# A two-layer encoder: conversions, residual loads and two evacuations put in another order around the end of attention and the end of the recurrence

## The chip, the cores and the metric

The kernel runs on one core of a Trainium2 chip. The metric is the device time of one execution in microseconds (us), start to end; less is better. Before the change three runs gave a median of 2369.04 us (2369.02 to 2370.54).

Names used below: PE or TensorE is the matrix engine, ACT is ScalarE, DVE is VectorE, POOL is GpSimd, SP is the engine whose queue issues nearly every transfer (DMA).

## The reference

Two layers over x (2048 positions, width 1024), each with a mixer, a gate and a post-norm. What matters here:

```python
# layer 0: forgetting attention, 16 heads of 64
s = q_t . k_s / 8 + cum[q] - cum[k];  p = softmax(causal(s));  o = p @ v
h = (o * silu(gate)) @ w_out
x = layer_norm(ALPHA * x + h) * g + b
# layer 1: u, gate = x @ w_in;  u = causal conv over 4 positions
r = sigmoid(u @ w_a + b_a);  i = sigmoid(u @ w_i + b_i)      # four blocks of 256
a = exp(-8 * r * softplus(-lam));  h = a*h_prev + sqrt(1 - a*a) * (i*u)
x = layer_norm(ALPHA * x + (h * silu(gate)) @ w_out) * g + b
```

Every product of the kernel is made of three matmuls on 32-bit operands: high by high, high by low and low by high. So each matmul operand exists as a high half, which ACT writes (a conversion by copying), and a low half, which DVE writes as the difference.

## The kernel before

The order on every engine is written out by hand; each engine runs its own list in order and waits on semaphores. The stages are: input projection of attention (to about 316 us), attention (to 1542.8 us), the first output projection with residual and norm, called the first merge here, with the transposes of its rows beside it (to about 1731 us), the second input projection together with the recurrence (to about 2171 us), and the second merge.

**Attention** (`attend`) goes over 8 pairs of heads. A pair has 32 steps, one for each block of 128 queries of its two heads. In a step PE makes scores (L832, L833), DVE takes them from PSUM and finds the least (L1009, L1006), ACT takes the exponential (L927), PE transposes (L846), ACT writes the high half of the transposed block (L937), DVE the low half (L1017), and PE multiplies by the values (L866). ACT's loop is `step(it, s, begun)`; after 32 steps of the last pair come six more, s = 32 to 37, that only drain what is open. A group is 256 queries of a head; there are 128. For each group ACT moves the sum out of PSUM (`move`, L952, or L955 and L956 for the last four), POOL adds and gates it (L791 to L808), and SP stores y (`store_y`, L731). The last four groups are gated by DVE instead (`finish`, L1042 to L1050), at the end of attention's list on DVE. They need `at_scale`, which SP loads in L724.

**The hook `beside(s)`** lets the next stage put work among attention's last steps. In the last pair ACT's and DVE's loops call it after each of the 32 steps. `weights_high(0, c)` on ACT (L1704, 128x1024) and `weights_low(0, c)` on DVE (L1826) convert block c of the first merge's weights; there are eight blocks. Blocks 0 to 3 are done in steps 28 to 31, blocks 4 to 7 behind attention.

**The first merge** starts with four row tiles at once: for each c from 0 to 7, PE runs 24 matmuls of L1586, six for each of tiles 0 to 3, and waits for m_split at c + 1 (the low half of weight block c) and for y_first, which covers two blocks of y. Block 7 of y is the last that attention stores, and block 6 shares its semaphore. Tiles 4 to 15 follow with 48 matmuls each. DVE takes a tile in `add_rows` (L1835 adds the residual, L1839 to L1843 the statistics), ACT takes a root (L1708), DVE ends it in `norm_rows` (L1849, L1851), POOL scales and shifts (L1565, L1567), SP stores the row (L1370) and loads the residual that is four rows on into the same buffer (L1362), once the store has landed. After tile 4 PE transposes the parameters (L1674, which waits for the sums of rows 0 to 3), then rows of the result (`turn`, L1625). DVE copies the parameters out (L1982) after it has summed row 4, and turn(1) waits for that copy.

**The end of the recurrence.** Steps 0 to 15 of the recurrence each evacuate projection tiles on ACT (`evacuate`, L1720) and take a root (`root`, L1757). The two need different function tables, so each switch has an ACT_TABLE_LOAD. In step 14 ACT does tile 60, root(13), tile 61, tile 62; then tile 63. The second merge's first tile reuses a PSUM bank and waits until tiles 60 and 61 are evacuated.

## Time and profile before

| what | value |
|---|---|
| median of three runs | 2369.04 us |
| profiled execution: time | 2364.96 us |
| profiled execution: span | 2363.2 us |
| granted TensorE clock, mean | 0.998 |
| PE busy | 2335.7 us, 99% |
| DVE busy | 1345.6 us, 57% |
| ACT busy | 1059.3 us, 45% |
| POOL busy | 618.4 us, 26% |

The span is the stretch from the first to the last instruction of the profiled execution; 1.8 us of its time lie around it. Times of rows are from the start of that span. A bracket at the end of a timeline row is the idle time ahead of the instruction and what ended it.

### The profile page before, as it was taken

To read this page: it belongs to the slowest core of one execution; us is meant where nothing else is said; L and a number is where in the kernel's file an instruction comes from. 1 tells how busy PE (TensorE), PEld (TensorE's weight loads), DVE (VectorE), ACT (ScalarE), POOL (GpSimd) and SP (SyncE) were. 2 spreads that over 40 slices of the span, in tenths; PEclk is the share of its full clock that TensorE was granted. 3 is DMA by queue.
4 is the path that set the end of the run, shared out by engine and by line. 5 is a ranking of instruction groups with operands and counts; after the bars stand their busy time and mean duration, and the time that the engine had idled before them with its cause. 6 is when DMAs were issued, how large, how long until landed. Compare 5 with 4: busy or idle time off the path is not lost. (4 is left out here: it accounts for less than half of the span.)

```text
span 2363.2 us, 36651 instructions
## 1 busy us (share of the span) xinstructions
PE 2335.7 (99%) x13373; PEld 2021.9 (86%) x13373; DVE 1345.6 (57%) x2772; ACT 1059.3 (45%) x1936; POOL 618.4 (26%) x718
## 2 busy tenths in 40 slices
PE   9999999999999999999999999999999999999998
PEld 7888889999887999989999899877888888887887
DVE  4221121241014998999889998836535565667733
ACT  3111111221114887878878788712024565657300
POOL 0000000000000456645666555525420000000354
PEclk9999999999999999999999999999999999999999
DMA  6444443342126455566555665385623353449572
GB/s 210 140 124 116 125 117 107 110 134 97 67 79 165 113 132 125 137 148 161 130 128 132 153 153 137 96 267 158 205 94 126 116 165 127 139 136 308 192 243 94
DMA packets 231227, 336.92 MB, mean 143 GB/s; under 512 B 19452, under 2 KB 154684, under 8 KB 225228
## 3 DMA queue, kind: packets, MB, share of 16 engines
q1 hardware_dynamic: 230536, 334.05, 49.6%
q8 instruction: 107, 1.75, 0.3%
q0 software_dynamic: 512, 0.53, 0.1%
q14 instruction: 72, 0.59, 0.1%
HBM read 199.89 MB, written 126.48 MB: 138 GB/s over the span
## 5 line engine op out<-in xcount | busy, mean ns | idle before, releaser
L937 ACT ACTIVATE at_ph<-at_tps 128x512 fp32r<-128x512 f32 (+3 forms) x640 | 310.8, 533 | 153.3 <-PE at_ops L866 106.6
L1017 DVE TENSOR_TENSOR at_pl<-at_tps,at_ph 128x512 fp32r<-128x512 f32 (+3 forms) x640 | 371.5, 603 | 14.1 <-ACT at_ph L937 14.0
L846 PE MATMUL at_tps<-ident,at_probs 128*128 128x128 f32 x2176 | 329.9, 274 | 1.6 <-DVE at_pl L1017 1.2
L380 ACT ACTIVATE pa_stg<-pa_ps 128x512 fp32r<-128x512 f32 (+1 forms) x120 | 71.7, 598 | 575.4 <-PE pa_ps L272 569.5
L866 PE MATMUL at_ops<-at_ph,at_val 128*128 128x256 f32 (+1 forms) x1152 | 326.0, 303 | 1.7 <-DVE at_pl L1017 1.7
L927 ACT ACTIVATE at_probs<-at_probs,at_least 128x128 f32<-128x128 f32 (+15 forms) x256 | 308.1, 1203 | 0.0
L272 PE MATMUL pa_ps<-pa_xh,pa_wh 128*128 128x512 f32 x760 | 298.8, 393 | 0.0
L866 PE MATMUL at_ops<-at_pl,at_val 128*128 128x256 f32 (+1 forms) x1152 | 298.1, 282 | 0.0
L272 PE MATMUL pa_ps<-pa_xh,pa_wl 128*128 128x512 f32 x760 | 297.3, 391 | 0.0
L272 PE MATMUL pa_ps<-pa_xl,pa_wh 128*128 128x512 f32 x760 | 296.9, 391 | 0.0
L846 PEld LDWEIGHTS at_tps<-ident,at_probs 128*128 128x128 f32 x2176 | 254.7, 141 | 34.1 <-DVE at_pl L1017 11.0
L832 PE MATMUL at_sps<-at_k,at_q 128*128 128x512 f32 (+3 forms) x640 | 261.1, 410 | 4.0 <-DVE at_probs L1009 3.2
L833 PE MATMUL at_sps<-at_k,at_q 68*128 68x512 f32 (+3 forms) x640 | 235.9, 369 | 0.0
L866 PEld LDWEIGHTS at_ops<-at_ph,at_val 128*128 128x128 f32 x1152 | 219.0, 190 | 16.5 <-DVE at_pl L1017 6.2
L866 PEld LDWEIGHTS at_ops<-at_pl,at_val 128*128 128x128 f32 x1152 | 220.1, 191 | 8.6
L1640 PE MATMUL re_banks<-re_xh,re_wh 128*128 128x512 f32 x512 | 200.0, 391 | 0.0
L1640 PE MATMUL re_banks<-re_xh,re_wl 128*128 128x512 f32 x512 | 199.4, 389 | 0.0
L1640 PE MATMUL re_banks<-re_xl,re_wh 128*128 128x512 f32 x512 | 199.2, 389 | 0.0
L791 POOL TENSOR_TENSOR at_att<-at_att,at_low_sum 64x256 f32<-64x256 f32 x128 | 93.8, 734 | 325.7 <-DMA at_low_sum<-at_att 310.6
L272 PEld LDWEIGHTS pa_ps<-pa_xh,pa_wl 128*128 128x128 f32 x760 | 142.6, 188 | 32.2
L272 PEld LDWEIGHTS pa_ps<-pa_xl,pa_wh 128*128 128x128 f32 x760 | 142.8, 188 | 30.7
L272 PEld LDWEIGHTS pa_ps<-pa_xh,pa_wh 128*128 128x128 f32 x760 | 142.8, 188 | 30.7
(204 smaller groups left out, 4503.7 us busy)
## 6 DMA issues: line engine op xcount, KB each, us to landing
at_q<-q_halves SPq DMA_DIRECT2D x45, 512.0 KB
at_k<-k_halves SPq DMA_DIRECT2D x45, 512.0 KB
q_halves<-pa_stg SPq DMA_DIRECT2D x32, 512.0 KB, 3.8
k_halves<-pa_stg SPq DMA_DIRECT2D x32, 512.0 KB, 3.7
v_halves<-pa_stg SPq DMA_DIRECT2D x32, 512.0 KB, 3.1
y_gated<-re_work SPq DMA_DIRECT2D x32, 512.0 KB, 2.9
at_val<-v_halves SPq DMA_DIRECT2D x15, 1024.0 KB, 7.4
pa_wst<-in_attn_w_in SPq DMA_DIRECT2D x14, 1024.0 KB, 7.1
```

Source lines behind the costliest of these rows:

```text
L272: mm = nc.tensor.matmul(out, lhs[p](c), rhs[q](c), start=(c == 0 and k == 0), stop=(c == KC - 1 and k == 2))
L380: nc.scalar.activation(out, source(kind, s), func, scale=scale).then_inc(evac_h, 1)
L791: nc.gpsimd.tensor_tensor(high_, high_, low_sum[:, n % FOLDS, :], ALU.add)\
L832: nc.tensor.matmul(out, q1[hp][:, i * P:(i + 1) * P], k1[hp][:, keys], start=True, stop=False)
L833: nc.tensor.matmul(out, q2[hp][0:K, i * P:(i + 1) * P], k2[hp][0:K, keys], start=False, stop=True)\
L846: mm = nc.tensor.transpose(tps[c % TB][:, k, :], probs[s % ROWS][:, t0:t0 + P], ident[:, :])
L866: mm = nc.tensor.matmul(ops[b][:, 0, c0:GW], val[hp][:, kt, :], t[b][:, kt, c0:GW], start=(kt == 0 and t is ph), stop=(kt == KT - 1 and t ...
L927: nc.scalar.activation(probs[s % ROWS][:, 0:w], probs[s % ROWS][:, 0:w], ACT.Exp, bias=least[:, s % ROWS, n_chunks[s] - 1:n_chunks[s]], sc ...
L937: nc.scalar.activation(ph[g % 2][:, j * PB:j * PB + n, i % 2 * P:(i % 2 + 1) * P], tps[c % TB][:, 0:n, :], ACT.Copy).then_inc(high_out, 1)
L1017: nc.vector.tensor_tensor(pl[g % 2][at], tps[c % TB][:, 0:n, :], raw(ph[g % 2][at]), ALU.subtract)\
L1640: mm = nc.tensor.matmul(psum(t), wt[:, b, k, :], chunk(xt, c)[:, k, :], start=(k == 0 and m == 0), stop=(k == KC - 1 and m == 2))
```

## The change

Five things stand in another place; what is computed is the same, by the same instructions.

1. `beside(s)` is no longer called after the last pair's 32 steps but after each of the six draining steps. At s = 36 it converts weight blocks 0, 1 and 2 (FIRST = 3) in a row; blocks 3 to 7 follow behind attention. That holds for ACT and for DVE.
2. SP loads the first four residuals not ahead of the last four y stores but behind the load of y block 7.
3. Behind that, SP's order of loads is new: residuals 0 and 1, y columns 2, residuals 2 and 3, gain and shift, parameters, y columns 3. Y columns 4 and 5 come in the row loop behind residuals 4 and 5, and the first strip of the next layer's weights behind residual 6.
4. DVE's `add_rows` is cut into `sum_rows` and `row_stats`. For rows 0 to 3 the sum of row n + 1 comes ahead of the norm of row n.
5. In step 14 of the recurrence ACT evacuates tiles 60 and 61, then takes root(13).

```diff
@@ attend: scalar(act, beside), and the same in vector(dve, beside)
             for it in range(1, PAIRS):
                 for s in range(STEPS):
                     step(it, s, True)
-                    if it == PAIRS - 1:
-                        beside(s)
             for s in range(STEPS, STEPS + 3 + TURN_LAG):
                 step(PAIRS - 1, s, False)
+                beside(s)
...
+    FIRST = 3
@@ recur: sync
-                    for m in range(RING):
-                        load_residual(0, m)
             at_sync(sp, behind)
             at["stored"](sp, GROUPS - 1)
             load_first_y(KC - 1)
+            for m in range(2):
+                load_residual(0, m)
+            load_y(0, 2)
+            for m in range(2, RING):
+                load_residual(0, m)
             load_gain(0)
-            for j in range(2, 4):
-                load_y(0, j)
...
-            load_strip(0)
-            for j in range(4, 6):
-                load_y(0, j)
+            load_y(0, 3)
             for n in range(ST - RING):
                 store_rows(0, n)
...
                 load_residual(0, n + RING)
+                if n < 2:
+                    load_y(0, n + 4)
+                if n == 2:
+                    load_strip(0)
@@ recur: scalar (vector alike, with weights_low)
             def beside(s):
-                if s >= 2 * ST - 4:
-                    weights_high(0, s - 2 * ST + 4)
+                if s == 2 * ST + 4:
+                    for c in range(FIRST):
+                        weights_high(0, c)
             at_scalar(act, beside)
-            for c in range(4, KC):
+            for c in range(FIRST, KC):
                 weights_high(0, c)
...
                 for k, t in enumerate(itertools.chain(*step_tiles(n))):
                     evacuate(t)
-                    if k == 0:
+                    if k == (1 if n == STEPS - 2 else 0):
                         if n:
                             root(n - 1)
@@ recur: vector
             for n in range(ST):
-                add_rows(0, n)
+                if n < RING:
+                    if n == 0:
+                        sum_rows(0, 0)
+                    row_stats(0, n)
+                    if n + 1 < RING:
+                        sum_rows(0, n + 1)
+                else:
+                    add_rows(0, n)
```

Line numbers in the changed kernel differ by a few. How the instructions stand on an engine, before and after, at three places:

ACT at the end of attention. Before the change (at_ph is the high half of the transposed blocks, re_xh<-re_xl_raw a weight conversion, the last rows are the moves of the last groups):

```order
L927 ACTIVATE at_probs,at_den<-at_probs,at_least 128x1792
L1704 ACTIVATE re_xh<-re_xl_raw 128x1024
L937 ACTIVATE at_ph<-at_tps 128x4x128 x3
L937 ACTIVATE at_ph<-at_tps 128x128
L927 ACTIVATE at_probs,at_den<-at_probs,at_least 128x1920
L955 ACTIVATE at_att<-at_ops 64x256
L956 ACTIVATE at_low_sum<-at_ops 64x256
L1704 ACTIVATE re_xh<-re_xl_raw 128x1024
L937 ACTIVATE at_ph<-at_tps 128x4x128 x3
L937 ACTIVATE at_ph<-at_tps 128x2x128
L927 ACTIVATE at_probs,at_den<-at_probs,at_least 128x2048
```

In the changed kernel, the rows from the last blocks of attention on:

```order
L937 ACTIVATE at_ph<-at_tps 128x4x128 x4
L949 ACTIVATE at_rden_rows<-at_ops 8x128
L955 ACTIVATE at_att<-at_ops 64x256
L956 ACTIVATE at_low_sum<-at_ops 64x256
L1706 ACTIVATE re_xh<-re_xl_raw 128x1024 x3
L955 ACTIVATE at_att<-at_ops 64x256
L956 ACTIVATE at_low_sum<-at_ops 64x256
L1706 ACTIVATE re_xh<-re_xl_raw 128x1024 x5
```

Four conversions have left the exponentials; three stand between the last two moves, five behind the last. DVE's low halves follow the same places, but its five stand behind the gating of the last four groups.

SP behind attention, in the changed kernel (re_work<-in_x are residuals, re_xh<-y_halves 128x16x256 is y columns 2, re_xl the same for 3, re_ya for 4, re_yb for 5, x<-re_work the stores of finished rows):

```order
L731 DMA y_halves<-at_scale 64x256
L731 DMA y_halves<-at_gate 64x256
L1422 DMA re_xh<-y_halves 128x2x256
L1422 DMA re_xl<-y_halves 128x2x256
L1361 DMA re_work<-in_x 128x1024 x2
L1358 DMA re_xh<-y_halves 128x16x256
L1361 DMA re_work<-in_x 128x1024 x2
L1365 DMA re_gain<-in_ln_g 128x1024
L1365 DMA re_shift<-in_ln_b 128x1024
```

and after the five parameter rows:

```order
L1358 DMA re_xl<-y_halves 128x16x256
L1369 DMA x<-re_work 128x1024
L1361 DMA re_work<-in_x 128x1024
L1358 DMA re_ya<-y_halves 128x16x256
L1369 DMA x<-re_work 128x1024
L1361 DMA re_work<-in_x 128x1024
L1358 DMA re_yb<-y_halves 128x16x256
```

Before, both of y columns 4 and 5 stood ahead of the first row store, and the four residuals ahead of the last four groups' y.

ACT in steps 14 and 15 of the recurrence, before (re_stg are evacuated tiles, L1757 is the root):

```order
L1720 ACTIVATE re_stg<-re_banks 128x512
L1757 ACT_TABLE_LOAD
L1757 ACTIVATE re_work<-re_work 128x1024
L1720 ACT_TABLE_LOAD
L1720 ACTIVATE re_stg<-re_banks 128x512 x3
```

and now:

```order
L1722 ACTIVATE re_stg<-re_banks 128x512 x2
L1759 ACT_TABLE_LOAD
L1759 ACTIVATE re_work<-re_work 128x1024
L1722 ACT_TABLE_LOAD
L1722 ACTIVATE re_stg<-re_banks 128x512 x2
```

One evacuation has moved ahead of the root and its two table loads; the number of loads is the same.

## Rows read from the trace of the kernel before

**Rows 1.** The page's first part: busy time, share of the span, instructions.
```profile
PE 2335.7 (99%) x13373; PEld 2021.9 (86%) x13373; DVE 1345.6 (57%) x2772; ACT 1059.3 (45%) x1936; POOL 618.4 (26%) x718
```
**Rows 2.** Waits of PE, 1500 to 1680 us: total, times, longest.
```profile
PE at_sps L832 <- DVE at_probs L1009: 2.6, 2, 2.0
PE re_banks L1625 <- DVE re_par L1982: 2.5, 1, 2.5
PE re_banks L1586 <- DMA re_xl<-y_halves: 1.8, 1, 1.8
PE re_banks L1674 <- DVE re_work L1835: 1.8, 1, 1.8
PE at_ops L866 <- DVE at_pl L1017: 1.7, 2, 0.9
PE at_tps L846 <- DVE at_pl L1017: 1.2, 1, 1.2
```
**Rows 3.** Waits of PE, 1680 us to the end.
```profile
PE re_banks L1586 <- issue: 2.4, 1, 2.4
```
**Rows 4.** Busy time by stretch; PEclk, DMA share and GB/s at the end.
```profile
1511.00:1516.00 5.00, 4.76 (x24) 4.44 (x25) 4.13 (x13) 3.57 (x6) 0.88 (x2) 0.66 0.00 0
...
2174.00:2178.00 4.00, 4.00 (x12) 3.13 (x12) 3.93 (x5) 0.92 (x3) 0.00 (x0) 0.57 0.97 312
```
**Rows 5.** Timeline of DVE: two of four weight conversions (start, duration, instruction).
```profile
1509.02 1.55 DVE L1826 TENSOR_TENSOR re_xl<-re_xl_raw,re_xh 128x1024 fp32r<-128x1024 f32 x1 [0.83 <-ACT re_xh L1704]
...
1527.81 1.47 DVE L1826 TENSOR_TENSOR re_xl<-re_xl_raw,re_xh 128x1024 fp32r<-128x1024 f32 x1
```
**Rows 6.** Timeline of ACT: a conversion's high half; the last move of attention.
```profile
1525.04 1.05 ACT L1704 ACTIVATE re_xh<-re_xl_raw 128x1024 fp32r<-128x1024 f32 x1
...
1543.03 0.38 ACT L955 ACTIVATE at_att<-at_ops 64x256 f32<-64x256 f32 x1 [3.95 <-PE at_ops L866]
```
**Rows 7.** Timeline of DVE: first and last operation of the last groups' gating.
```profile
1548.51 0.42 DVE L1042 TENSOR_TENSOR at_gate<-at_scale,at_gate 64x256 f32<-64x256 f32 x1 [9.62 <-DMA at_scale<-inverse_sums]
...
1554.82 0.42 DVE L1050 TENSOR_TENSOR at_gate<-at_y,at_scale 64x256 fp32r<-64x256 f32 x1
```
**Rows 8.** Timeline of PE: first matmul of the first merge.
```profile
1542.83 0.45 PE L1586 MATMUL re_banks<-re_xh 128*128 128x512 f32 x1
```
**Rows 9.** Timeline of POOL: gating alone, and beside a DVE conversion.
```profile
1508.76 0.73 POOL L805 TENSOR_TENSOR at_yh<-at_att,at_gate 64x256 fp32r<-64x256 f32 x1
1509.45 1.70 POOL L806 TENSOR_TENSOR at_y<-at_att,at_gate 64x256 f32<-64x256 f32 x1
```
**Rows 10.** Chain that ended last (start, duration, what): the last y.
```profile
1564.52 7.42 DMA y_halves<-at_gate
```
**Rows 11.** The same chain: row 0 stored, residual 4 loaded.
```profile
1595.73 12.90 DMA x<-re_work
...
1608.69 4.18 DMA re_work<-in_x
```
**Rows 12.** Timeline of DVE: the norm of row 2, then the sum of row 3.
```profile
1597.70 0.16 DVE L1849 RECIPROCAL re_rstd<-re_rstd 128x1 f32<-128x1 f32 x1 [0.27 <-ACT re_rstd L1708]
1597.90 2.16 DVE L1851 TENSOR_SCALAR re_work<-re_work,re_mean_var,re_rstd 128x1024 f32<-128x1024 f32 x1
1599.98 1.21 DVE L1835 SCALAR_TENSOR_TENSOR re_work<-re_work,re_banks 128x1024 f32<-128x1024 f32 x1
```
**Rows 13.** The chain: 96 matmuls before the last stall, and behind it.
```profile
2099.96 21.80 PE re_banks L1640 x96
...
2173.74 23.62 PE re_banks L1586 x96
```
**Rows 14.** Timeline of ACT: root(13), and evacuations of tiles 61 to 63.
```profile
2170.67 1.06 ACT L1757 ACTIVATE re_work<-re_work 128x1024 f32<-128x1024 f32 x1
...
2173.04 1.58 ACT L1720 ACTIVATE re_stg<-re_banks 128x512 f32<-128x512 f32 x3
```
**Rows 15.** Timeline of DVE: what takes root(13).
```profile
2172.58 1.22 DVE L1940 TENSOR_TENSOR re_work<-re_work 128x1024 f32<-128x1024 f32 x1
```

More of the change, by code:

```diff
@@ L1077, in vector @@
                     step(it, s, True)
-                    if it == PAIRS - 1:
-                        beside(s)
             for s in range(STEPS, STEPS + 3 + TURN_LAG):
                 step(PAIRS - 1, s, False)
+                beside(s)
             for n in range(ALL - LAG, ALL):
@@ L1827, in weights_low, with sum_rows @@
                     .then_inc(m_split, 1)
-            def add_rows(r, n):
-                m, b = ST * r + n, n % 2
+            def sum_rows(r, n):
+                m = ST * r + n
                 dve.wait_ge(r_loaded[n % RING], 16 * (m // RING + 1))
@@ L1836, in add_rows, with row_stats @@
                                                op0=ALU.mult, op1=ALU.add).then_inc(summed, 1)
+            def row_stats(r, n):
+                m, b = ST * r + n, n % 2
+                row = residual(r, n).rearrange("p (h d) -> p h d", h=DH)
                 dve.wait_ge(summed, m + 1)
@@ L1844, in add_rows @@
                     .then_inc(stat, 1)
+            def add_rows(r, n):
+                sum_rows(r, n)
+                row_stats(r, n)
             def norm_rows(r, n):
@@ L1970, in beside @@
             def beside(s):
-                if s >= 2 * ST - 4:
-                    weights_low(0, s - 2 * ST + 4)
+                if s == 2 * ST + 4:
+                    for c in range(FIRST):
+                        weights_low(0, c)
             at_vector(dve, beside)
-            for c in range(4, KC):
+            for c in range(FIRST, KC):
                 weights_low(0, c)
             for n in range(ST):
-                add_rows(0, n)
+                if n < RING:
[6 more added lines that the diff above has]
+                    add_rows(0, n)
                 if n == RING:
```

## The prediction, written before the result was known

> **What bounds the kernel now.** I read the page's busy times first: PE is busy 99% of the span, the next engine 57% [rows 1]. So only time in which PE waits, or runs at a lower clock, can be won. Next the waits of PE: from 1500 to 1680 us, where attention ends and the first merge begins, they are 2.6 + 2.5 + 1.8 + 1.8 + 1.7 + 1.2 = 11.6 us [rows 2]; behind that there is one of 2.4 us [rows 3]. Then the granted clock by stretch. Behind the longest wait in attention (2.0 us, at about 1509 to 1511) the clock over 5 us is 0.66, and behind the wait of 2.4 us it is 0.57 over 4 us [rows 4]: PE stood idle and ran on at its lower level, 1.2 GHz, for most of these stretches. The first costs (1 - 0.66) x 5 = 1.7 us. The second can be had more directly: 96 matmuls take 21.80 us ahead of the stall and 23.62 behind it [rows 13], 1.8 us more. All in all 11.6 + 2.4 + 1.7 + 1.8 = 17.5 us are in reach. Last I read who ends each wait, in the timelines and in the chain that ended last.
>
> **Conversions out of attention's last steps.** Each of the four low halves takes DVE 1.2 to 1.55 us, and as DVE's list is in order it also waits for ACT's high half: 0.83 us idle and then 1.55 us of work at 1509.02, and DVE's next taking of scores, at 1510.5, is what PE's 2.0 us wait for [rows 2, 5]. Without these 2.4 us DVE would take the scores at 1508.2, before PE asks. So the 2.0 go and, with no idle time ahead, the 1.7 of the low clock too. The other 0.6 of that line stand behind another conversion of the same kind: gone. That makes 2.6 + 1.7 = 4.3. The drain's waits are 1.2 and 1.7, both on low halves of attention (L1017). The first stands behind the conversion at 1527.81, 1.47 long [rows 5]; what follows is the latency of transpose, high half, low half, which no conversion causes. The bounds here are 0 and 2.9; I take 1.3, close to that one conversion. Sum of this part: 5.6, bounds 2.5 (a new wait eats half of the steady part) and 7.2.
>
> **Where the conversions go.** ACT idles 3.95 us ahead of its last move at 1543.03 [rows 6]. Three high halves, 1.05 each, fit behind 1539.1: they end near 1542.2 and the move is not late. On DVE the low halves start about 1540.1 and end about 1544; it idles until 1548.5, when `at_scale` lands [rows 7]. PE's first matmul of the merge, at 1542.83 [rows 8], needs only block 0, ready at about 1541.5. Block 3 is the delicate one. On DVE its low half is now queued behind the gating of the last four groups, which ends at 1554.82 + 0.42 = 1555.2 [rows 7]: ready at 1556.5. PE wants it after three blocks of 24 matmuls, each 24/96 x 21.80 = 5.45 us [rows 13]: 1542.83 + 16.35 = 1559.2. So there are 2.7 us to spare, all on one shift, since both sides move with the end of attention.
>
> But POOL is beside it. Its gating operation takes 0.73 us alone and 1.70 us where DVE converts [rows 9], 0.97 more. Three conversions now lie beside POOL's gating of the last groups it handles, on whose end SP's order of the `at_scale` load hangs. Three times 0.97 is 2.9 us later, 0.2 more than is to spare. I count 0.3 us, bounds 0 and 1.
>
> The Trainium skill (SBUF — State Buffer, "SBUF: two separate sides") calls the port pair of DVE and POOL an exclusive lock for the whole instruction, on which the loser is fully blocked. By that rule the trace agrees in kind (1.70 against 0.73), and the delay would be up to the full length of three conversions; that is a rival below.
>
> **The last y.** The last of the stores of the last four groups lands 7.42 us after its issue; only then is y block 7 loaded, and PE waits 1.8 us for it [rows 2, 10]. Four residuals, 2.1 MB, stand ahead of these stores; at the 312 GB/s of a full queue [rows 4] they are 6.7 us of the transfer engines' time. Without them the stores leave and land some 5 to 7 us earlier, block 7 is there about 4 us before PE wants it. Gain 1.8, bounds 0 and 1.8. What is late instead: residual 0, wanted when PE has ended tile 0 (1542.83 + 7 x 5.45 + 1.4, about 1582), is now issued behind block 7 (about 1567): 15 us for half a MB. Y columns 2, wanted at 1542.83 + 8 x 5.45 = 1586.4, are 2.1 MB behind 1.6 MB: 12 us at 312 GB/s, so about 1579. Gain and shift are wanted by POOL near 1588 and need 3 to 4 us more. All hidden, with 6 us or more.
>
> **Sum of row n + 1 ahead of the norm of row n.** PE waits 1.8 us at L1674 for the sum of row 3 [rows 2]. That sum starts at 1599.98, behind the norm of row 2: 0.27 idle for ACT's root, 0.16, and 2.16 while POOL works [rows 12]. In the new order this norm (2.6 with its gaps) comes behind, and the root of each row has the next sum for cover. The sum of row 3 comes about 3 us earlier, counted from the first sum, and the first sum comes earlier by the 1.8 of the last y, as PE does. 3 is more than 1.8: gain 1.8, bounds 0 and 1.8. It costs row 0's norm 1.0 us of delay (1.21 for the sum less the root's wait), hence POOL's first row, whose store has slack since PE reaches turn(0) only after tile 4.
>
> **Residual 4.** PE waits 2.5 us at turn(1) for the parameters' copy, which DVE does after the sum of row 4 [rows 2]. That waits for the residual: store of row 0, 12.90 us from issue to landing, then 4.18 for the load [rows 11]. That store landed late behind 4.2 MB of y columns 4 and 5; these now stand behind residuals 4 and 5. Ahead of the store are only y columns 3. I take 4 to 5 us for the landing. Then the residual is held by the wait that transpose 0 is done (just after tile 4, about 1599 with the 1.8 gained but without the shift of attention) and 4.18 for its own landing: 1603.5, the copy 3 us later at 1606.5. PE has tile 5 to do, 10.9 us, until 1610. So 3.5 us to spare: gain 2.5, bounds 0 and 2.5. Y columns 4 are then issued at 1600, wanted by tile 8, past 1630.
>
> **Evacuation of tile 61 ahead of root(13).** The first tile of the second merge waits for it. Before, tile 61 came after root(13), which starts at 2170.67 and takes 1.06, and a table load; it started at 2173.04, three tiles in 1.58, so it ended near 2173.6 and PE went on at 2173.74 [rows 13, 14]. The view puts this wait down to "issue" [rows 3], but the two times fit. Now the tile is out near 2170. PE gets there at 2171.3 and goes on at once: 2.4 and, with no idle time, the 1.8 of the low clock, 4.2 in all; bounds 1.5 and 4.2 (something else ends the wait just behind). The root gets 0.5 us later, to 2170.67 + 1.06 + 0.5 = 2172.2, and DVE takes it at 2172.58 [rows 15]: still hidden, by 0.35 us. Tile 63, wanted by the second tile of the merge 11 us on, keeps its place. DVE's later steps there wait for PE's tiles, so they come earlier with it.
>
> **Sum.** 5.6 - 0.3 + 1.8 + 1.8 + 2.5 + 4.2 = 15.6 us. On the profiled execution's 2364.96 that gives 2349.4. The median of the runs is 4.1 us above the profiled execution, for reasons that the trace does not hold; I take the difference from the median: 2369.04 - 15.6 = 2353.4. From there to the end PE has no wait that the shift could uncover: from 1680 to 2171 it ran through [rows 3], and its suppliers follow its own results.
>
> **Rivals.**
> - *The end of attention is bound by latency, not by the conversions.* For: two of its waits are in the drain, and DVE is nearly full there. Against: the longest wait, 2.0 of 2.6, ends straight behind a conversion and holds the price of the clock as well [rows 2, 4, 5]. Then this part gives 2.5 instead of 5.6: 2356.5.
> - *The merge keeps its waits.* The DMA queue stays full through this stretch, so the last y, row 3 or residual 4 come as late as before, measured from PE, which now gets there earlier. For: 12.90 us landings. Against: 6.7 us of residuals and 4.2 MB of y columns have left these places. It gives back 1.8 + 1.8 + 2.5 = 6.1: 2359.5.
> - *POOL is blocked in full by the three conversions.* By rows, the most is their own length, 3 x 1.2 = 3.6 us: `at_scale` and DVE's gating come 3.6 later, block 3 at 1560.1 against 1559.2, a wait of 0.9 instead of 0.3, and the last y still has room: 2354.0. The rule of the skill named above would put it here.
> - *Slower than before: y columns 4 starve tile 8.* They are no longer loaded ahead but issued at about 1600 behind residual 4, and tile 8 wants them at about 1586.4 + 4 x 10.9 + 5 x 0.9 = 1635. From that point PE would stand until they land; to lose the 15.6 they must land behind 1650, 50 us after issue, where 2.1 MB take 6.7 us at 312 GB/s. It would also need the stores of rows 0 to 2 to hang behind the columns. At 1660, 10 us worse: 2379.
>
> **How the numbers follow.** The forecast, with its own range 2351.5 to 2356, gets 0.6 (the full block of POOL within it 0.15); latency in attention 0.17; the merge keeping its waits 0.14; not faster in some way that I do not see 0.06; slower by y columns 0.03. The likeliest is 2353.4. All 17.5 won would be 2351.5, and I leave 1 us for scatter below; upward I take in nearly all of the merge's rival: 2350.5 to 2359.5. What a measurement of this kernel can tell from no change is about 0.2%, 4.7 us: faster 0.93, within it 0.04, slower 0.03.
>
> **What would show it.** In the new trace no PE wait of 2 us on L1009 near 1505 and a granted clock of 1.0 there; the merge's first matmul near 1537; no wait on y block 7, at the parameters' transpose and at turn(1); the row-0 store landing in some 5 us; no stall between the last projection tile and the second merge, and 21.8 us for its first 96 matmuls. I would be wrong if PE's first matmul of the merge came later than 1540, if a wait for the low half of block 3 above 1 us appeared, or if tile 6 or 8 waited for y.

## The result, and the profile after

The changed kernel takes 2347.77 us (median of 4 runs, 2347.49 to 2349.76) against 2369.03 for the kernel before (4 runs, 2368.94 to 2370.54) in the same measurement: ratio 0.9911, 95% interval 0.9893 to 0.9928. It is 21.3 us faster where 15.6 were forecast, and lies below the low end of the range, 2350.5. A second measurement (e5 below) gives 2348.14 against 2367.68, 19.5 us. The profiled execution of after took 2347.98 us, its span is 2346.2 and its mean granted clock 0.999.

| part, from profile to profile | before | after | gain | forecast |
|---|---|---|---|---|
| attention's last stretch to the merge's first matmul | 60.5 (to 1542.83) | 53.5 (to 1536.75) | 7.0 | 5.6 |
| first merge, to the start of tile 6 (three waits, and block 3) | 75.2 (to 1618.02) | 68.5 (to 1605.29) | 6.65 | 6.1 - 0.3 |
| last wait and the 96 matmuls behind it | 2.42 + 23.62 | 21.78 | 4.26 | 4.2 |
| start of the kernel (waits for loads of x) | | 0.93 later | -0.93 | 0 |
| sum | 2364.96 | 2347.98 | 17.0 | 15.6 |

The first stretch begins at the same matmul, 1482.31 before and 1483.24 after. The rest of the 21.3 is in no term: 4.1 us by which before's median stands over its profiled execution, and 0.2 by which after's stands under its own.

The busy times of after; the instructions are as many as in [rows 1], PE is busy 5.9 us less:

```profile
PE 2329.8 (99%) x13373; PEld 2018.4 (86%) x13373; DVE 1346.3 (57%) x2772; ACT 1059.1 (45%) x1936; POOL 619.8 (26%) x718
```

PE's waits in after, 1500 to 1680 us (total, times, longest). One of the six rows of [rows 2] is left, a little smaller; between 1680 us and the end, where [rows 3] had 2.4, there is none.

```profile
PE at_ops L866 <- DVE at_pl L1016: 1.5, 2, 0.9
```

The stretch at the end of attention by busy time, before (its columns: length, then PE, PEld, DVE, ACT and POOL with their instructions, granted clock, DMA share, GB/s):

```profile
1482.30:1542.80 60.50, 54.84 (x386) 48.65 (x386) 48.93 (x120) 44.95 (x87) 36.49 (x48) 0.97 0.40 116
```

and in after:

```profile
1483.20:1536.90 53.70, 52.20 (x388) 47.43 (x387) 46.30 (x118) 43.83 (x86) 35.05 (x48) 1.00 0.44 125
```

Idle time of PE has gone from 5.66 to 1.50, 4.2 us, and PE's busy time for the same work from 54.84 to 52.20. Of these 2.6, 1.8 are the low clock behind the wait of 2.0: from the matmul that ends this wait to a later one of the same line, before takes 4.82 us and after 3.03.

```profile
1511.24 0.50 PE L832 MATMUL at_sps<-at_k,at_q 128*128 128x512 f32 x1 [1.99 <-DVE at_probs L1009]
...
1516.06 0.48 PE L832 MATMUL at_sps<-at_k,at_q 128*128 128x512 f32 x1
```

These are the two in before; in after the same two start at 1510.03 and 1513.06. The other 0.8 us is time in which before's PE counted as busy and yet got on more slowly, beside its waits for DVE; most of it lies around the wait of 0.6 near 1524.

The timeline of PE in after: the two waits of the drain and the merge's first matmul (the wait ahead stands in brackets).

```profile
1525.41 0.38 PE L866 MATMUL at_ops<-at_ph,at_val 128*128 128x256 f32 x1 [0.60 <-DVE at_pl L1016]
...
1532.88 0.39 PE L866 MATMUL at_ops<-at_ph,at_val 128*128 128x256 f32 x1 [0.89 <-DVE at_pl L1016]
...
1536.75 0.45 PE L1588 MATMUL re_banks<-re_xh 128*128 128x512 f32 x1
```

ACT in after, three high halves in a row and the move behind them: it still idles 1.10 us ahead of that move (3.95 before, [rows 6]), so in this execution the conversions cost attention nothing. In the last row tiles 60 and 61 are out at 2158.2, ahead of root(13).

```profile
1532.91 2.94 ACT L1706 ACTIVATE re_xh<-re_xl_raw 128x1024 fp32r<-128x1024 f32 x3
...
1536.95 0.38 ACT L955 ACTIVATE at_att<-at_ops 64x256 f32<-64x256 f32 x1 [1.10 <-PE at_ops L866]
...
2157.14 1.09 ACT L1722 ACTIVATE re_stg<-re_banks 128x512 f32<-128x512 f32 x2
```

DVE in after: three low halves, the first gating of the last groups, block 3, and the sums of rows 3 and 4.

```profile
1533.98 4.98 DVE L1829 TENSOR_TENSOR re_xl<-re_xl_raw,re_xh 128x1024 fp32r<-128x1024 f32 x3 [1.16 <-ACT re_xh L1706]
...
1544.90 0.42 DVE L1041 TENSOR_TENSOR at_gate<-at_scale,at_gate 64x256 f32<-64x256 f32 x1 [5.93 <-DMA at_scale<-inverse_sums]
...
1551.56 1.21 DVE L1829 TENSOR_TENSOR re_xl<-re_xl_raw,re_xh 128x1024 fp32r<-128x1024 f32 x1
...
1587.53 1.22 DVE L1838 SCALAR_TENSOR_TENSOR re_work<-re_work,re_banks 128x1024 f32<-128x1024 f32 x1
...
1596.28 1.22 DVE L1838 SCALAR_TENSOR_TENSOR re_work<-re_work,re_banks 128x1024 f32<-128x1024 f32 x1
```

POOL beside the conversions: operations that take 0.73 alone take 1.55, 1.72 and 1.60.

```profile
1533.79 0.73 POOL L799 TENSOR_TENSOR at_gate<-at_scale,at_gate 64x256 f32<-64x256 f32 x1
1534.65 1.55 POOL L805 TENSOR_TENSOR at_yh<-at_att,at_gate 64x256 fp32r<-64x256 f32 x1
1536.17 1.72 POOL L806 TENSOR_TENSOR at_y<-at_att,at_gate 64x256 f32<-64x256 f32 x1
1537.96 1.60 POOL L808 TENSOR_TENSOR at_yl<-at_y,at_yh 64x256 fp32r<-64x256 f32 x1
```

SP's queue in after: the last y store is issued, y block 7's load starts 4.5 us later (before, that store alone took 7.42, [rows 10]); and the store of row 0 is issued, residual 4's load 4.4 us later (before 12.90, [rows 11]). Each load waits for the landing of the store, so 4.5 and 4.4 are the most that the landings took.

```profile
1557.99 0.60 SPq L731 DMA_DIRECT2D y_halves<-at_gate  x1
...
1562.54 0.36 SPq L1422 DMA_DIRECT2D re_xh<-y_halves  x1
...
1588.27 0.35 SPq L1369 DMA_DIRECT2D x<-re_work  x1
1592.65 0.34 SPq L1361 DMA_DIRECT2D re_work<-in_x  x1
```

The second half of y block 7 is issued at 1562.94 and lands 6.2 us later by the DMA view, at 1569.1. PE takes it at 1569.47. So PE doesn't wait for the last y any more, but only by some 0.3 us.

From the chain that ended last: tile 6, and the first 96 matmuls of the second merge, which follow the last projection tile at once (23.62 in [rows 13]).

```profile
1605.29 10.90 PE re_banks L1588 x48
...
2158.58 21.78 PE re_banks L1588 x96
```

### The profile page after: what moved, and what is told of

Read it like the earlier page. It is cut to its first block, busy times and chain, and to the rows that moved or that the text cites. A ratio compares the mean times of both kernels' runs of the same rounds, so it can differ in the third digit from the quotient of the medians.

```text
span 2346.2 us, 36651 instructions
## 1 busy us (share of the span) xinstructions
PE 2329.8 (99%) x13373; PEld 2018.4 (86%) x13373; DVE 1346.3 (57%) x2772; ACT 1059.1 (45%) x1936; POOL 619.8 (26%) x718
## 3 DMA queue, kind: packets, MB, share of 16 engines
q8 instruction: 107, 1.75, 0.3%
## 4 chain that ended last, share of the span: by engine, by line
PE 97%; DVE 1%; issue 0%; DMA 0%; ACT 0%; SPq 0%; DVEq 0%; ACTq 0%
PE pa_ps L272 29%; PE re_banks L1642 15%; PE re_banks L1588 15%; PE at_ops L866 11%; PE at_tps L846 10%; PE at_sps L832 6%; PE at_sps L833 5%; PE re_banks L1654 4%; PE pa_tps L272 1%; DVE at_probs L1008 1%; PE re_banks L1627 1%; PE pa_tps L264 0%; DMA pa_stg<-in_x 0%; DVE at_pl L1016 0%; DVE at_probs L1005 0%
```

## The experiments

There are twelve runs, each measured together with the kernel before, its reference; two of them are before and after once more. The edits are named by their places: attention (number 1 of the change), merge (2, 3 and 4 together), root (5). Theory A says that each edit takes away its waits and the low clock behind them, and that the 4.1 us by which before's median stands over its profiled execution are low clock that before has in most executions and had not in that one. The rival B says that one part brings more than its waits.

### The kernel before, once more (e1_same)

No edit.

> The kernel before, unchanged. Its profiled execution took 2364.96 us, its timed ones 2369.03. Theory A (low clock): the timed executions hold a low-clock stretch or two of 1.7 us behind waits of PE near 1575, 1600 or 1615 us, which the profiled one escaped; then a new profile of about 2369 shows a granted clock below 1.0 behind at least one of these waits. Theory B (end of attention): the extra 4.1 us stand in more or longer waits between 1500 and 1543. Rival C (the profile as such): a new profile shows 2365 again with all stages as they were, and the 4.1 us cannot be seen in any trace.

Measured: 2367.82 us (10 runs, 2363.34 to 2371.61), against 2367.41 for 27 runs of the same kernel as reference (2362.46 to 2371.10); 1.0002 [0.9993, 1.0012]. Its profiled execution took 2367.57, 2.6 us more than the one I predicted from. In that trace two stretches by busy time (columns as above; clock third from the end):

```profile
1512.00:1516.00 4.00, 4.00 (x24) 3.70 (x24) 3.26 (x9) 2.58 (x5) 0.24 (x1) 0.67 0.00 0
...
1532.00:1536.00 4.00, 4.00 (x22) 4.00 (x23) 1.40 (x4) 1.20 (x2) 0.00 (x0) 0.61 0.67 129
```

The first is the stretch of [rows 4]. The second lies behind two waits of attention's drain, 1.23 and 0.81, and there the execution that I predicted from ran at full clock behind the same two. Of four microseconds at 0.61, 1.6 are lost. The last wait was longer too:

```profile
PE re_banks L1586 <- issue: 3.1, 1, 3.1
```

1.6 and 0.7 make 2.3 of the 2.6 us. So the low clock and the length of a wait differ between executions of one kernel, and one trace holds only one draw of them. This execution lies at the median of the runs below, so it shows what stands between the first profile and a usual run. All runs of the kernel before that ran beside these twelve (48) have a median of 2367.4 us and a mean granted clock of 0.9966. Sorted by that clock, which is given in steps of 0.001: 0.998, 12 runs, median 2365.50; 0.997, 11 runs, 2367.30; 0.996, 19 runs, 2367.68; 0.995, 6 runs, 2369.27. The runs of after lie at 0.998 to 0.999.

### Attention's edit alone (e2_att_only)

```diff
 (before)        for s in range(STEPS):
                     step(it, s, True)
-                    if it == PAIRS - 1:
-                        beside(s)
             for s in range(STEPS, STEPS + 3 + TURN_LAG):
                 step(PAIRS - 1, s, False)
+                beside(s)
...
+    FIRST = 3
...
-                if s >= 2 * ST - 4:
-                    weights_high(0, s - 2 * ST + 4)
+                if s == 2 * ST + 4:
+                    for c in range(FIRST):
+                        weights_high(0, c)
```

The same stands on DVE with `weights_low`, and both loops behind attention start at FIRST and not at 4.

> Only edit 1, conversions behind attention's last rows. From profile against profile the stage gave 6.9 us (merge's first matmul at 1542.83 - 0.7 of start noise against 1536.91 - 1.6). Theory A: 2369.0 - 6.9 = 2362, unless the waits that stay in the merge lose their clock: 2362 to 2364. Theory B: 2369.0 - 6.9 - 4.1 = 2358. The merge keeps waits of 1.8, 1.8 and 2.5 us.

Measured: 2361.23 (9 runs, 2360.52 to 2364.08), 0.9974 [0.9964, 0.9984], 6.2 us faster than its reference. Attention's stretch takes 53.54 us, as in after. But the waits of the merge are not those of before:

```profile
PE re_banks L1585 <- DMA re_xl<-y_halves: 5.1, 1, 5.1
PE re_banks L1673 <- DVE re_work L1835: 1.8, 1, 1.8
PE at_ops L866 <- DVE at_pl L1016: 1.5, 2, 0.9
PE re_banks L1624 <- DVE re_par L1983: 0.8, 1, 0.8
```

The wait for the last y has grown from 1.8 to 5.1 and that at turn(1) shrunk from 2.5 to 0.8. The merge's transfers do not come earlier by as much as PE does, so it gives a part of the 7 us back: 3.3 more on the first wait, 1.7 less on the last. The matmuls behind the long wait had the low clock (0.64 over 1574 to 1578). By the two profiled executions this edit brings 3.95 us: 7.0, less 1.6 for the waits and about as much for this clock. The medians say 6.2.

### The merge's edits alone (e3_merge_only)

The edits 2, 3 and 4 in the kernel before, with the lines of the change's diff for SP and for DVE's row loop.

> Only edits 2, 3 and 4: loads and the order of sums in the first merge. Profile against profile this stage gave 6.8 us. Theory A: 2369.0 - 6.8 - 4.1 = 2358. Theory B: 2369.0 - 6.8 = 2362. Both: no PE wait from 1550 to 1680 us.

Measured: 2359.14 (7 runs, 2358.43 to 2362.05), 0.9969 [0.9958, 0.9981], 8.3 us faster. The merge has no wait left; attention's and the last one (3.2) stand. From its first matmul to tile 6 the merge takes 68.5 us, as in after: by the traces the edits bring 6.65, of which 6.1 are the waits of the forecast. That the rest of the 8.3 is low clock behind these waits in other executions of before is not shown; the next run has one such stretch.

### Root's edit alone (e4_root_only)

```diff
-                    if k == 0:
+                    if k == (1 if n == STEPS - 2 else 0):
```

> Only edit 5, the two evacuations. Prediction: 2.4 us of wait and 1.8 of low clock go, 2364.8; my text's lower bound was 1.5, 2367.5. Both theories the same: 2364.8. If the extra 4.1 us were a second low-clock stretch at the end of the recurrence, it would be 2360.7.

Measured: 2362.36 (10 runs, 2360.16 to 2365.43), 0.9978 [0.9969, 0.9987], 5.0 us faster. The 96 matmuls in this kernel's chain:

```profile
2170.79 21.76 PE re_banks L1586 x96
```

4.2 was the price in the trace of before, and 3.1 to 3.5 us of wait in other executions (e1, e3, e10) make 4.9 to 5.3 of it; in e2 the wait was 2.4 again. The sum of the three parts is 6.2 + 8.3 + 5.0 = 19.5 us, what e5 shows for the whole. That they meet so closely is partly luck: each part is known to some 2 us by its interval, and the parts are not independent, as e2 and the runs e6 to e9 show.

This trace is also the clearest on the clock. Attention is before's, with waits of 1.7 on the scores (2.0 in before) and of 1.2 in the drain, and has none of the low clock:

```profile
1482.20:1541.90 59.70, 53.70 (x387) 47.16 (x386) 48.67 (x120) 44.72 (x87) 35.90 (x49) 1.00 0.41 118
...
1577.00:1581.00 4.00, 3.96 (x11) 3.16 (x12) 0.00 (x0) 0.00 (x0) 0.00 (x0) 0.62 1.03 359
```

And yet this stretch is only 0.8 us shorter than before's 60.5. At full clock PE gets to the next scores earlier than DVE has taken the last ones from PSUM, and there it has a wait that before has not:

```profile
1510.86 0.50 PE L832 MATMUL at_sps<-at_k,at_q 128*128 128x512 f32 x1 [1.70 <-DVE at_probs L1009]
...
1517.34 0.50 PE L832 MATMUL at_sps<-at_k,at_q 128*128 128x512 f32 x1 [0.68 <-DVE at_probs L1009]
```

Counted from the same matmul near 1483, PE is 1.8 us ahead of before when the low clock ends (1515.7 in before), and 0.9 behind the wait at 1517.34. So with the conversions in their old place this low clock costs the kernel at most 0.9, since DVE holds PE just behind it. The full 1.8 come only when the conversions go as well.

The second row of the first fence stands behind its wait for the last y, 2.26 us long. In the trace of before, the same wait (1.8) had no low clock behind it. All traces with the waits of before, taken together: behind the wait on the scores near 1510 the clock is low in four of five (before, e1, e3, e9; not e4), behind the drain's in two of five (e1, e9), behind that for the last y in one of three (e4; before and e1 not), behind the last wait in five of five (before, e1, e2, e3, e10). Behind the 1.8 us at the parameters' transpose it is full in all four (before, e1, e2, e4), and behind the 2.5 and 2.3 us at turn(1) in both (before, e1). So some of the waits are followed by a stretch at 1.2 GHz in one execution and not in the next; such a stretch makes PE itself 1.6 to 1.8 us later.

### After, once more (e5_after_again)

No edit.

> The changed kernel, unchanged, beside the three below. If the extra gain is low clock that comes and goes behind the waits of the kernel before, then this one, which has no wait above 1 us left from 1500 us on, scatters little: 2347.5 to 2350, and its runs have a mean granted clock of 0.998 to 0.999 where the kernel before has 0.995 to 0.997. Rival, that the whole distribution of both moves alike with the chip: scatter of 8 us here too.

Measured: 2348.14 (4 runs, 2347.52 to 2350.42) against 2367.68 (11 runs), 0.9919 [0.9905, 0.9934]; 19.5 us. Against 2367.4, the median of all runs of before, after gains 19.6. So 1.6 of the 21.3 in the first measurement are its four reference runs, which all lay high, and the change is worth some 19.5. After is not free of low clock either. In this trace it is 0.72 over 8 to 12 us and 0.86 over 12 to 16, behind the wait of 2.0 for the loads of x at the start of the kernel, and attention comes 0.5 us later than in the first trace of after.

### Residuals ahead of the last y again (e6_residuals_back)

```diff
 (after)
+                    for m in range(RING):
+                        load_residual(0, m)
...
             load_first_y(KC - 1)
-            for m in range(2):
-                load_residual(0, m)
             load_y(0, 2)
-            for m in range(2, RING):
-                load_residual(0, m)
```

> The changed kernel with the four residual loads back ahead of the last four groups' y stores; all other edits stay. The prediction's own price for this was 1.8 us: 2349.6. The run with edit 1 alone showed that the wait for y block 7 becomes 5.1 us when PE comes earlier and the transfers don't; theory of the transfer engines as a floor: 5.1 plus 1.7 of low clock behind it, 2354 to 2355. Rival: since y columns 2 no longer share the queue it is in between, near 2351.

Measured: 2356.30 (4 runs, 2355.47 to 2356.70), 0.9952 [0.9937, 0.9967]; 8.2 us slower than e5. In the timeline of PE the wait on y block 7 is 6.86 us, and the four microseconds from 1575 on stand at a granted clock of 0.50 throughout:

```profile
1575.66 0.77 PE L1586 MATMUL re_banks<-re_xh 128*128 128x512 f32 x1 [6.86 <-DMA re_xl<-y_halves]
```

```profile
1575.00:1579.00 4.00, 3.34 (x8) 2.69 (x9) 0.00 (x0) 0.00 (x0) 0.00 (x0) 0.50 1.10 364
```

6.9 of wait and half of the 3.3 us of busy time in this stretch, 1.7, make 8.5; by the medians it is 8.2. This place of the residuals costs 1.8 by the wait in before, and 8.2 once attention ends earlier.

### The sums behind the norms again (e7_sums_back)

```diff
 (after)     for n in range(ST):
-                if n < RING:
-                    if n == 0:
-                        sum_rows(0, 0)
-                    row_stats(0, n)
-                    if n + 1 < RING:
-                        sum_rows(0, n + 1)
-                else:
-                    add_rows(0, n)
+                add_rows(0, n)
```

> The changed kernel with add_rows in one piece again (edit 4 undone). Prediction's step: the wait at the parameters' transpose comes back with 1.8 us and nothing else moves: 2349.6. If low clock follows a wait of that length at times: 2349.6 to 2351.3 and more scatter.

Measured: 2350.07 (4 runs, 2349.11 to 2351.01), 0.9927 [0.9910, 0.9944]; 1.9 us slower than e5, and one wait in PE's timeline:

```profile
1592.30 0.24 PE L1676 MATMUL re_banks<-ident,re_rows 64*128 64x64 f32 x1 [1.57 <-DVE re_work L1838]
```

The forecast's 1.8 for this edit holds: this wait did not grow when attention became shorter.

### The old order of loads behind block 7 (e8_order_back)

```diff
 (after)     load_first_y(KC - 1)
-            for m in range(2):
-                load_residual(0, m)
-            load_y(0, 2)
-            for m in range(2, RING):
+            for m in range(RING):
                 load_residual(0, m)
             load_gain(0)
+            for j in range(2, 4):
+                load_y(0, j)
...
-            load_y(0, 3)
+            load_strip(0)
+            for j in range(4, 6):
+                load_y(0, j)
...
-                if n < 2:
-                    load_y(0, n + 4)
-                if n == 2:
-                    load_strip(0)
```

> The changed kernel with the loads behind y block 7 in the old order (residuals 0 to 3, gain and shift, y columns 2 and 3, parameters, strip, y columns 4 and 5, then the first row store); the residuals stay behind block 7. Prediction's step: the row-0 store lands behind 4.2 MB of columns, turn(1) waits 2.5 us again: 2350.3. By the run with edit 1 alone, where this wait was 0.8, it could be as little as 2348.6. If y columns 2 come too late for tile 4, a wait on them shows.

Measured: 2359.83 (8 runs, 2358.19 to 2363.42), 0.9969 [0.9958, 0.9979]; 11.7 us slower than e5, where the forecast has 2.5 for this edit. Timeline of PE, two waits:

```profile
1585.79 0.50 PE L1585 MATMUL re_banks<-re_xh 128*128 128x512 f32 x1 [2.62 <-DMA re_xh<-y_halves]
...
1615.02 3.68 PE L1624 MATMUL re_banks<-ident,re_work 128*128 128x128 f32 x16 [4.26 <-DVE re_par L1999]
```

The chain that ended last shows row 0's store and residual 4 as in [rows 11], 12.83 and 4.38. The clock behind the two waits:

```profile
1586.00:1590.00 4.00, 4.00 (x12) 3.13 (x12) 3.96 (x4) 0.11 (x1) 3.30 (x3) 0.61 1.10 348
...
1615.00:1619.00 4.00, 3.98 (x18) 3.89 (x19) 2.04 (x4) 3.54 (x8) 1.85 (x1) 0.50 0.23 41
```

2.6 + 4.3 are waits. Behind the first, 0.39 x 4 = 1.6 are lost to the clock; behind the second, 16 transposes take 3.68 where after's take 1.75 to 1.97, and the 48 matmuls behind them 12.06 instead of 10.9: 1.8 + 1.2. That is 11.5 of the 12.5 us by which the merge of this execution is longer than that of after. The execution is itself a slow one of the eight, 2362.6 where the median is 2359.83; 2.1 us of that are the start of the kernel, with the clock at 0.50 over 12 to 16 us. So the trace names the causes, and for the size the 11.7 of the medians stand. The first wait is new: y columns 2 stand behind four residuals, and tile 4 now wants them earlier than these transfers bring them.

### After without attention's edit (e9_no_att)

The diff of e2, the other way round, on after.

> The changed kernel with edit 1 undone (the four conversions back among attention's last steps). Edit 1 alone gave only 6.2 us, since PE then waited 5.1 for y block 7. Here the merge is in its new order and gives nothing back. Theory: the whole of the stage's 7.0 us comes back, plus low clock behind a second wait in some runs, 2355.1 to 2356.8 against 2348.1 of the changed kernel. The prediction's step, 5.6 less 0.3: 2353.4.

Measured: 2355.51 (4 runs, 2355.13 to 2356.11) against 2366.43 (10 runs), 0.9952 [0.9937, 0.9967]; 7.4 us slower than e5. The reference of e9 to e12 lies at 2366.43, 1.25 below that of e5; set against their own reference, each of the four is 1.2 us further from after than the difference to e5 says, and this one 8.6. Its trace has low clock behind the scores (0.62 over 1512 to 1516) and behind the drain (0.57 over 1532 to 1536), and attention's last stretch takes 62.1, 8.6 more than after's. With the merge free, attention's edit brings 7.4 to 8.6, alone (e2) 6.2.

### After without root's edit (e10_no_root)

The diff of e4, the other way round, on after.

> The changed kernel with edit 5 undone (tile 61 behind root(13)). Theory and prediction's step: a wait of 2.4 to 3.2 us and 1.8 of low clock, 2352.3 to 2353.1. Rival, that the wait is only long where the merge ran late: 2350.

Measured: 2352.53 (4 runs, 2350.62 to 2354.19), 0.9937 [0.9920, 0.9953]; 4.4 us slower than e5. The profiled execution is the slowest of the four. In its timeline of PE, the wait and what follows it, then the same place in the chain:

```profile
2161.87 0.77 PE L1588 MATMUL re_banks<-re_xh 128*128 128x512 f32 x1 [3.53 <-issue]
```

```profile
2161.87 24.71 PE re_banks L1588 x96
```

24.71 - 21.78 = 2.9 behind a wait of 3.5, 6.4 in this one; the median says 4.4, or 5.6 against its own reference.

### One block ahead (e11_first_1) and four (e12_first_4)

```diff
 (after)
-    FIRST = 3
+    FIRST = 1     # e12: 4
```

> The changed kernel with FIRST = 1: only block 0 is converted ahead of the last groups' gating, blocks 1 to 7 behind it. Tests what is queued behind the gating on DVE. Gating ends near 1550 (1.7 us earlier, as two conversions less stand beside POOL), block 1 is ready at 1551.1, PE wants it at 1542.4: a wait of 8.7 us and 1.7 of low clock, 2358.5. Rival (the order of conversions on DVE does not matter since PE is bound by y): 2348.

Measured: 2359.11 (5 runs, 2358.61 to 2359.35), 0.9968 [0.9955, 0.9981]; 11.0 us slower than e5. The timeline of PE, at the second block:

```profile
1550.18 0.79 PE L1588 MATMUL re_banks<-re_xh 128*128 128x512 f32 x1 [8.63 <-DVE re_xl L1829]
```

Block 1's low half stands in DVE's list behind the gating, which waits for `at_scale`. The wait is 8.63, where 8.7 was expected: what stands in DVE's order decides, and it can be read ahead. In this run only one POOL operation takes 1.55, and DVE's gating starts at 1542.27, 6.4 us behind the merge's first matmul (1535.86). In after it is 8.15 behind. Two conversions fewer beside POOL are 1.7 us, and by the lengths of the two operations 0.99 + 0.87 = 1.9.

> The changed kernel with FIRST = 4: block 3 as well ahead of the gating. ACT's four high halves just fill its idle slot; POOL's gating has a fourth conversion beside it and comes some 0.9 us later, and with it at_scale. Block 3 had 0.4 us to spare in the changed kernel and did not stall PE: no change, 2348.1 within 0.5. Rival, if POOL's delay reaches the last y: 2349 to 2350.

Measured: 2348.13, 2348.67, 2351.93 and 2352.86 us, median 2350.30; 0.9930 [0.9915, 0.9945]. The trace (of the 2348.13) has a fourth POOL operation at more than its 0.73 and a short wait at the last y:

```profile
1538.93 1.71 POOL L791 TENSOR_TENSOR at_att<-at_att,at_low_sum 64x256 f32<-64x256 f32 x1
```

```profile
1569.44 0.47 PE L1588 MATMUL re_banks<-re_xh 128*128 128x512 f32 x1 [0.38 <-DMA re_xl<-y_halves]
```

The gating starts 8.1 us behind the merge's first matmul, as in after, but POOL's last operation is 1.0 later, and with it the last y. In after the last y has 0.3 us to spare; here it has none. Whether that makes the 4 us between the runs is open: two of the four are as fast as after, and the profiled one, with the wait of 0.38, is the fastest. FIRST = 4 is not better than 3, and no kernel of the twelve beats after.

## Why the prediction was wrong, point by point

**What bounds the kernel: right.** Only PE's waits and its low clock could be won; five rows of [rows 2] and that of [rows 3] are gone, and PE got no new wait behind 1500 us. What the prediction named as its signs came out its way: no wait at L1009, the merge's first matmul at 1536.75, no wait in the merge, the row-0 store in 4.4 us, 21.78 for the 96 matmuls.

**The step that failed: from the profiled execution to the median.** "The median of the runs is 4.1 us above the profiled execution, for reasons that the trace does not hold; I take the difference from the median: 2369.04 - 15.6 = 2353.4." This holds only if the 4.1 us stay when the waits go. They did not: after's median is 0.2 us below its profile. Together with it fails the pricing of the low clock at only the two waits behind which that one trace had it; the floor "All 17.5 won would be 2351.5" has the same fault, for this sum too stands on the median.

e1 and e9 show the low clock behind the drain's waits, e4 behind that for the last y, where the trace I predicted from had none. Some of these waits draw their 1.6 to 1.8 us anew in each execution. The change took away the waits, and with them these draws; only that at the start of the kernel is left (e5, e8). Taken from the profiled execution, the same sum gives 2364.96 - 15.6 = 2349.4, and all 17.5 give 2347.5: after is 2347.8. That these last two meet is luck: after keeps 1.5 us of waits and starts attention 0.9 later, and it gained about as much that no term held.

How many such stretches the runs near 2369 have is not seen in a trace, since none of them was profiled; that their clock is lower (0.995 to 0.996, against 0.998 at 2365.5) is a correlation over 48 runs. Of the 4.1 us, 1.6 are the few reference runs against the median of 48, and 2.5 the difference of that median from the profile, for which e1 shows 1.6 of clock in the drain and 0.7 of wait in one execution. So the 5.7 us from 2353.4 to 2347.8 are 4.1 of this step, 1.4 by which the terms of the sum fell short, and 0.2 between after's profile and its median.

**Attention: right mechanism, too small.** 5.6 was forecast, 7.0 measured (by the medians of e9 7.4 to 8.6; e2's trace has 53.54 us for the stretch). Matmul beside matmul, before's PE falls behind after's by 2.1 us at the wait of 2.0, by 1.8 under the low clock behind it, by 1.5 around the wait of 0.6 near 1524, and by 1.6 at the two waits of the drain. The forecast had 2.0, 1.7, 0.6 and 1.3. So the wait and the clock were sized right, and the term that I did not have is the 0.9 us around the short wait, where PE is neither idle nor at the low clock and yet gets on more slowly; the profile page says that a busy PE need not be at its peak. That the 1.7 of the clock comes in full hangs on the conversions going with it: by e4, without the low clock alone, PE would have gained 0.9 at most. The rival of latency (2.5) falls.

**POOL and block 3: right size, no stall.** The delay was worked out as 3 x 0.97 = 2.9. DVE's gating starts 8.15 us behind the merge's first matmul where it started 5.68 behind it: 2.5 later, and the three POOL operations are 0.82 + 0.99 + 0.87 = 2.7 longer. Two of the conversions account for 1.7 of it (e11). Block 3 is ready at 1552.8 and wanted at 1536.75 + 16.35 = 1553.1, some 0.3 to spare, so the term is 0 and not 0.3, within its bounds. The rival that POOL is blocked for the full 3.6 us is not seen in the gating. What neither of the two had: DVE is slowed as well. Three low halves take 4.98 us, 1.66 each, where one takes 1.21 at 1551.56 with POOL idle. The Trainium skill (SBUF — State Buffer, "SBUF: two separate sides") describes a lock under which the loser is blocked and the winner goes on. Here three POOL operations took 1.55 to 1.72 beside DVE, each about twice its 0.73, and the conversions 1.4 times their length; these rows look like two engines that take turns, not like one that stands still for a whole instruction; no run tests how they share.

**The merge: the sum right, the parts not apart.** 6.1 was forecast and 6.65 measured; PE falls behind by 2.1 at the last y, 1.8 at the parameters' transpose and 2.7 at turn(1), at full clock. But 1.8, 1.8 and 2.5 are the prices at the place where PE was before. With attention 7 us shorter, the last y would have been 5.1 late (e2) or 6.9 (e6), and the old order of loads costs 11.7 (e8), not 2.5. By these runs the transfers were a floor a few us below PE's own time, so the edits to the transfers earn their waits and also what the edit to attention would else have lost. My rival "the merge keeps its waits" gave 6.1 back; with the merge as it was (e2) the waits are 5.1 + 1.8 + 0.8 = 7.7, and low clock besides. It had 0.14 and it falls: landings of 4.5 and 4.4 us in place of 7.42 and 12.90, when the megabytes ahead of them are gone. Residual 0, y columns 2, gain and shift were hidden, as worked out. But the last y was not "there about 4 us before PE wants it": it had 0.3 us (1569.1 against 1569.47). It landed 8.3 us earlier than before, 6.1 of which are attention's earlier end; this step had 5 to 7 on top of that. It left out POOL's delay, 2.5, which holds these stores back as well as block 3, and the load took 6.2 us where it took 5.0.

**The norm's order: right**, 1.9 against 1.8 (e7). **The end: right in this trace**, 4.26 against 4.2; over executions 4.4 to 5.6 (e4, e10), since the wait is 2.4 to 3.5 us long. The trace of before named it "issue"; e4 takes it away by nothing but ACT's order, so the reading of the two times in [rows 13, 14] was right. **Slower by starved y columns 4: falls**; PE has no wait there.

## What to carry to other kernels

Take a gain from the profiled execution itself, not from the median of three runs that lies above it: part of the gap can be low clock behind the very waits that the change takes away, and part the scatter of so few runs. Where a kernel has several waits of 1 to 3 us, price each with a stretch of low clock that it may or may not have, and profile the unchanged kernel a second time, which shows the spread for one run. Then look what PE meets behind such a stretch: if another engine holds it there, the low clock costs less than its length. When the compute ahead of a stretch of transfers is made shorter, look up how much room each transfer has, as the edit that reorders the queue may have to pay for more than the waits that are there to be seen.

## What the runs showed of the hardware

- PE's clock behind a short wait is not the same in each execution. Behind the drain's waits of 1.23 and 0.81 it was full in before, e3 and e4, and 0.61 and 0.57 over four microseconds in e1 and e9. Behind 2.0 to 2.1 near 1510 it was low in before, e1, e3 and e9, and full behind 1.7 in e4. A stretch makes PE 1.6 to 1.8 us later; in before, a wait of 0.7 that it takes away gives half of that back. 48 runs of one kernel reach from 2362.5 to 2371.1, those of after (both measurements) from 2347.5 to 2350.4.
- A small store behind queued loads waits for their bytes: 512 KB landed in 12.90 and 12.83 us with y columns 4 and 5 ahead (before, e8) and in 4.4 at most without them.
- A DVE conversion (128x1024) and a POOL operation (64x256) slow each other in after: from 1.21 to 1.66 us, and from 0.73 to between 1.55 and 1.72.
- The start is not fixed: waits for the loads of x in the first 12 us are 1.5 us in before and 3.1 in after, and in e8 the same matmul of attention comes 2.1 us later than in after. In e5 and e8 the clock is low behind these waits (0.86 and 0.50 over 12 to 16 us), in the other traces it is full.

The waits behind the last of these points, from the first 340 us of before, and of after:

```profile
PE pa_tps L264 <- DMA pa_stg<-in_x: 1.5, 2, 1.3
```

```profile
PE pa_tps L264 <- DMA pa_stg<-in_x: 3.1, 3, 2.5
```
